# Expert order at the end of a mixture-of-experts stage: expert 30's down weights and products ahead of expert 31's gate and up

## The chip, the cores and the metric

One core of a Trainium2 chip runs the whole kernel. The metric is the device time of one execution in microseconds, the median of several runs. Engines: TensorE (PE, with its weight loads PEld), VectorE (DVE), ScalarE (ACT), GpSimd (POOL), SyncE (SP), and 16 DMA engines that all queues share.

## What is computed

One layer of a hybrid decoder over 512 prompt tokens and 64 sample tokens (576 rows of 1024), in float32. Three branches come first (gated MLP, RWKV, memory attention), then their merge, and then the part that matters here: a mixture of 32 experts in 4 groups. Each token picks one group and two experts in it.

```python
for gi in range(N_GROUPS):
    h = jax.nn.silu(jnp.einsum('nd,edf->nef', xt, e_wg[gi])) * jnp.einsum('nd,edf->nef', xt, e_wu[gi])
    out = out + jnp.einsum('nef,efd->nd', h * comb[:, gi, :, None], e_wd[gi])
...
h = h + hier_moe(rmsnorm(h, norm2_g), ...)
y = rmsnorm(h, final_g)
```

Each expert has gate and up weights of 1024 x 512 and down weights of 512 x 1024, 2 MB each, 6 MB per expert and 192 MB in all.

## The kernel before, in words

The experts run in turn, 0 to 31, each on a list of at most 64 tokens that the kernel made just before. Every engine has its own program, written out by hand as a Python loop over `e` from 0 to 32; the programs meet through counters (`Steps`), in which the order of the names given at the top (`pe_m`, `act_e`, `dve_e`, lines 556 to 562) must be the order in which the engine finishes them. `wait(engine, name)` waits until the step of that name is done.

- **Weights (SP, `moe_sp`).** `load(e, n, halves)` (line 571) moves gate (n = 0), up (1) or down (2) weights of expert `e` into slot (3e + n) mod 9, in halves of 1 MB (128 partitions x 2048 floats), each half with a semaphore of its own. The nine slots hold three experts. In round `e` of the loop from line 592, SP waits for the first gate and up products of expert `e - 3` ("gh"), loads the first halves of gate and up of `e`, does the same for the second halves ("gu"), and then waits for the down products of `e - 4` ("d") and loads the down weights of `e - 1`. All this goes through one queue, in that order.
- **Products (PE, `moe_pe`).** In round `e`: `gate_up(e)` (a first and a second half, each behind the semaphores of its weights; gate goes to PSUM partitions 64 to 127, up to 0 to 63), `turn_in(e + 1)` (transposes of the next expert's tokens), `down(e - 1)` (two halves), `turn_h(e)` (transposes of the hidden rows of `e`). So the down products of an expert run behind the gate and up products of the next.
- **ACT.** `sg` = SiLU of the gate sums (L823), and the copy of the transposed tokens into `xs` (L816).
- **DVE.** Round `e`: `h2` = `sg` times the up sums (step "h", L927), the copy of the output rows of `e - 1` from PSUM into `yo` ("y", L932), and the copy of the transposed hidden rows into `ht` (L937).
- **POOL.** Gathers each expert's tokens (L998) three experts ahead and scatters its output rows `yo` to memory (L1009) behind step "y".

When both counters of scattered rows are complete, SP loads the rows of both experts of each token (L612), DVE adds them to `h` (L960, L962), and the rows are normalised and stored. An `If` at the end of each engine's program handles lists of over 64 tokens; here none is that long.

In the trace, L628 and L629 are gate and up products (16 records of each per expert), L635 the down products (16), L754 and L781 the transposes, L574 the weight loads.

Of the kernel before, what the change touches and what calls it, by code (L numbers as in the profile page):

```python
# [50 lines left out]
EX = NG * NE  # L51
# [106 lines left out]
def build(nc, x_prompt, x_sample, state_rwkv_S, state_rwkv_shift, cache_mem_k, cache_mem_v, mem_prompt,  # L158
# [6 lines left out]
    with ctx:  # L165
# [15 lines left out]
        def sem(name):  # L181
            return ctx.enter_context(nc.semaphore(name))

        banks8 = ctx.enter_context(nc.psum_tensor("bank", [128, 8, 512], F32))
        psum = [banks8[:, b, :] for b in range(8)]
# [146 lines left out]
        h = sb("h", [128, 5, D], F32, h_at)  # L332
# [151 lines left out]
        def before_in_lane(c):  # L484
# [55 lines left out]
        scattered = [sem("scattered0"), sem("scattered1")]  # L540
# [13 lines left out]
        dve_t = Steps(sem("dve_t"), ["clear", "sumsq", "ms", "rstd", "lg", "dg", "sel", "places", "rows", "lists", "addr", "de", "c12", "tab"])  # L554
        pool_t = Steps(sem("pool_t"), ["far", "rows", "xg"])
        pe_m = Steps(sem("pe_m"), [x for e in range(EX + 1) for x in
                                   ([("t", 0)] if e == 0 else []) + ([("gh", e), ("gu", e)] if e < EX else []) + ([("t", e + 1)] if e + 1 < EX else [])
                                   + ([("d", e - 1)] if e else []) + ([("ht", e)] if e < EX else [])])
        act_e = Steps(sem("act_e"), [x for e in range(EX) for x in ([("xs", 0)] if e == 0 else []) + [("silu", e)]
                                     + ([("xs", e + 1)] if e + 1 < EX else [])])  # L560
        dve_e = Steps(sem("dve_e"), [x for e in range(EX + 1) for x in ([("h", e)] if e < EX else []) + ([("y", e - 1)] if e else [])
                                     + ([("ht", e)] if e < EX else [])])
        act_f = Steps(sem("act_f"), [x for t in range(5) for x in (("sq", t), ("root", t))])
        dve_f = Steps(sem("dve_f"), ["clear", ("sum", 0)] + [x for t in range(1, 5) for x in (("sum", t), ("inverse", t - 1), ("y", t - 1))]
# [4 lines left out]
        def moe_sp(sp):  # L569

            def load(e, n, halves=(0, 1)):
                slot = (3 * e + n) % NSLOT
                for f in halves:
                    sp.dma_start(slots[slot][:, 2048 * f:2048 * f + 2048], (wgu[n] if n < 2 else wdn)[e][:, f, :]).then_inc(eslot_loaded[slot][f], 16)  # L574

            for n in range(3):
                load(0, n)
            sp.dma_start(fgb[:, :], final_g.rearrange("(a d) -> a d", a=1).to_broadcast([128, D])).then_inc(fg_loaded, 16)
            sp.wait_ge(unit_used, len(units) - 1)
            for n in range(2):  # L580
                load(1, n)
            sp.wait_ge(unit_used, len(units))
            load(1, 2)
            load(2, 0)
            dve_t.wait(sp, "lg")
            sp.wait_ge(x2_stored, 80)
            load(2, 1)
            dve_t.wait(sp, "c12")
            for n in range(2):
                sp.wait_ge(gathered[n], 16)  # L590
            load(2, 2)
            for e in range(3, EX + 1):
                if e < EX:
                    for f in range(2):
                        pe_m.wait(sp, ("gu" if f else "gh", e - 3))
                        load(e, 0, (f,))
                        load(e, 1, (f,))
                if e > 3:
                    pe_m.wait(sp, ("d", e - 4))
                    load(e - 1, 2)  # L600
                if e == 10:
                    sp.wait_ge(listed, 160)
                    for p in (0, 64):
                        sp.dma_start(tab[p:p + 64, :, :], tab_d.rearrange("(j s e) a -> s j (e a)", j=SPAN, s=CAP))\
                            .then_inc(tab_loaded, 16)
            general_sp(sp)

            for n in range(2):
                sp.wait_ge(scattered[n], 16 * (EX // 2))
            for t, (t0, tn) in enumerate(TILES):  # L610
                for k in range(2):
                    sp.dma_start(yb[t][0:tn, D * k:D * k + D], y_d.rearrange("(n k) d -> n k d", k=2)[t0:t0 + tn, k, :])\  # L612
                        .then_inc(yb_loaded[t][k], 16)
            for t in range(4):
                dve_f.wait(sp, ("y", t))
                sp.dma_start(y_prompt[0, 128 * t:128 * t + 128, :], h[:, t, :]).then_inc(stored, 16)
            dve_f.wait(sp, ("y", 4))
            sp.dma_start(y_sample.rearrange("b t d -> (b t) d"), h[0:NS, 4, :]).then_inc(stored, 16)
            sp.wait_ge(stored, 16 * (6 + NB + 5))
# [109 lines left out]
        def moe_pe(pe):  # L729

            for n in (3, 4, 5):
                rows_step(pe, OUTS - 1, n)

            idle_products(pe, 7, 30)
            dve_t.wait(pe, "sel")
            places = psum[5][:, 0:6 * EX].rearrange("p (t e) -> p t e", e=EX)
            pe.matmul(places, before[:, :], sel[:, :, :], start=True, stop=False, skip_group_check=True)
            for o in range(5):
                mm = pe.matmul(places[:, o + 1:6, :], ones[:, :], sel[:, o, :].unsqueeze(1).to_broadcast([128, 5 - o, EX]),
                               start=False, stop=(o == 4), skip_group_check=True)  # L740
            pe_t.done(mm, "pos")
            idle_products(pe, 7, 6)
            dve_t.wait(pe, "rows")
            for n in range(10):
                tn = TILES[n % 5][1]
                for p in (0, 64):
                    mm = pe.matmul(psum[6][p:p + 64, 0:2 * EX], place1[0:tn, n, :], row1[0:tn, n, :, :], start=(n == 0), stop=(n == 9))
            pe_t.done(mm, "lists")
            idle_products(pe, 7, 28)

            def turn_in(e):
                pe.wait_ge(gathered[e % 2], 16 * (e // 2 + 1))
                for c in range(4):
                    mm = pe.transpose(psum[2][:, 128 * c:128 * c + 128], xg[e % 2][:, c:512:4], ident[:, :])  # L754
                pe_m.done(mm, ("t", e))

            def gate_up(e):
                act_e.wait(pe, ("xs", e))
                if e >= 2:
                    dve_e.wait(pe, ("h", e - 2))  # L760
                for f in range(2):
                    for n in range(2):
                        pe.wait_ge(eslot_loaded[(3 * e + n) % NSLOT][f], 16 * ((3 * e + n) // NSLOT + 1))
                    mm = expert_in(pe, psum[e % 2], xs[e % 2], slots[3 * e % NSLOT], slots[(3 * e + 1) % NSLOT], range(4 * f, 4 * f + 4))
                    pe_m.done(mm, ("gu" if f else "gh", e))

            def down(e):
                dve_e.wait(pe, ("ht", e))
                if e >= 2:
                    dve_e.wait(pe, ("y", e - 2))  # L770
                for f in range(2):
                    pe.wait_ge(eslot_loaded[(3 * e + 2) % NSLOT][f], 16 * ((3 * e + 2) // NSLOT + 1))
                    mm = expert_out(pe, psum[4 + e % 2], ht[e % 2], slots[(3 * e + 2) % NSLOT], range(2 * f, 2 * f + 2))
                pe_m.done(mm, ("d", e))

            def turn_h(e):
                dve_e.wait(pe, ("h", e))
                if e >= 1:
                    dve_e.wait(pe, ("ht", e - 1))
                for f in range(4):  # L780
                    mm = pe.transpose(psum[3][:, CAP * f:CAP * f + CAP], h2[:, 256 * (f // 2) + f % 2:256 * (f // 2) + 256:2], ident[0:CAP, 0:CAP])  # L781
                pe_m.done(mm, ("ht", e))

            turn_in(0)
            for e in range(EX + 1):
                if e < EX:
                    gate_up(e)
                if e + 1 < EX:
                    act_e.wait(pe, ("xs", e))
                    turn_in(e + 1)  # L790
                if e:
                    down(e - 1)
                if e < EX:
                    turn_h(e)
            general_pe(pe)
# [44 lines left out]
        def moe_dve(dve, seq):  # L840
# [78 lines left out]
            seq(dve.tensor_tensor(c12[:, 0, :], pg[:, 1, :], pg[:, 5, :], ALU.mult))  # L919
            dve_t.done(dve.tensor_tensor(c12[:, 1, :], c12[:, 0, :], pg[:, 3, :], ALU.mult), "c12")  # L920

            for e in range(EX + 1):
                if e < EX:
                    act_e.wait(dve, ("silu", e))
                    if e >= 1:
                        pe_m.wait(dve, ("ht", e - 1))
                    dve_e.done(dve.tensor_tensor(h2[:, :], sg[:, :], psum[e % 2][0:64, :], ALU.mult), ("h", e))  # L927
                if e:
                    pe_m.wait(dve, ("d", e - 1))
                    if e >= 3:  # L930
                        dve.wait_ge(scattered[(e - 1) % 2], 16 * ((e - 1) // 2))
                    dve_e.done(dve.tensor_copy(yo[(e - 1) % 2][:, :], psum[4 + (e - 1) % 2][:, :]), ("y", e - 1))  # L932
                if e < EX:
                    pe_m.wait(dve, ("ht", e))
                    if e >= 2:
# [1837 lines left out]
```

## Time and profile before

| | |
|---|---|
| time, median of 3 runs | 1372.13 us (1372.07 to 1373.95) |
| span of the profiled execution | 1372.3 us |
| PE busy | 1212.8 us, 88% |
| PEld busy | 898.1 us, 65% |
| DVE busy | 415.2 us, 30% |
| ACT busy | 328.7 us, 24% |
| POOL busy | 98.6 us, 7% |
| queue q1 (SP's and ACT's loads and stores) | 270.60 MB |
| queue q0 (POOL's gathers and scatters) | 9.46 MB |

The core is profiled on its own, and nothing is to be added to the span. A share of busy time is a mean over stages that differ: the branches and their projections fill the first 850 us, the experts the stretch from there to 1341 us, and the last stage the rest.

### The profile page before, as it was taken

What the parts mean: (1) busy time and instruction counts of PE and PEld (TensorE: products, weight loads), DVE (VectorE), ACT (ScalarE), POOL (GpSimd) and SP (SyncE); (2) the same over time, 40 slices, a digit from 0 to 9 for tenths busy, and PEclk for the clock granted to TensorE, in tenths of its full rate; (3) what the DMA queues carried; (4) which work ended last, traced back from release to release, by engine and by line L of the source; (5) the groups of instructions that cost most, each with busy time, mean ns of one, the idle gap of its engine ahead of it and who ended that gap; (6) DMA issues with size and microseconds to landing.
All of it is one profiled execution on the core that took longest, in us unless ns stands there. A gap on an engine that the chain in (4) does not pass through costs nothing.

```text
span 1372.3 us, 23959 instructions
## 1 busy us (share of the span) xinstructions
PE 1212.8 (88%) x10652; PEld 898.1 (65%) x10652; DVE 415.2 (30%) x712; ACT 328.7 (24%) x549; POOL 98.6 (7%) x141
## 2 busy tenths in 40 slices
PE   4999999999998889999999998999878887778880
PEld 4989998987878778999999878433323333233330
DVE  4336632334262353333333315111001010000115
ACT  5445332333222343232222313100001000000102
POOL 3000000000000000000000000123111111111100
PEclk8999999998999899999999999999999999999995
DMA  7110105000312363323323648999999999999986
GB/s 225 62 32 1 33 6 155 4 3 5 93 65 88 89 186 121 93 77 85 89 73 108 229 166 308 366 419 375 405 404 419 420 420 420 419 420 419 419 341 213
DMA packets 114786, 283.97 MB, mean 207 GB/s; under 512 B 25011, under 2 KB 72325, under 8 KB 90106
## 3 DMA queue, kind: packets, MB, share of 16 engines
q1 hardware_dynamic: 108586, 270.60, 52.9%
q0 software_dynamic: 5440, 9.46, 1.8%
q10 hardware_dynamic: 656, 2.36, 0.4%
q8 instruction: 85, 1.39, 0.4%
q14 instruction: 19, 0.16, 0.0%
HBM read 274.11 MB, written 15.61 MB: 211 GB/s over the span
## 4 chain that ended last, share of the span: by engine, by line
PE 65%; DMA 20%; DVE 7%; SPq 3%; ACT 2%; issue 2%; POOL 1%; POOLq 0%; DVEq 0%; ACTq 0%
DMA slot<-in_e_wu_dram 17%; PE bank L1299 7%; PE bank L628 7%; PE bank L1248 6%; PE bank L1250 6%; PE bank L1249 6%; PE bank L635 4%; SPq L574 3%; DMA slot<-in_e_wd_dram 2%; PE bank L1410 2%; PE bank L1412 2%; PE bank L1411 2%; PE bank L1474 2%; PE bank L1478 2%; PE bank L1476 1%
## 5 line engine op out<-in xcount | busy, mean ns | idle before, releaser
L628 PE MATMUL bank<-slot,xs 128*64 128x512 f32 x512 | 248.6, 635 | 69.5 <-DMA slot<-in_e_wu_dram 68.1
L629 PE MATMUL bank<-slot,xs 128*64 128x512 f32 x512 | 250.2, 637 | 0.5 <-issue 0.5
L628 PEld LDWEIGHTS bank<-slot,xs 128*64 128x64 f32 x512 | 69.7, 145 | 212.0 <-issue 210.6
L1248 PE MATMUL bank<-xnh,wh 128*128 128x256 f32 (+1 forms) x448 | 133.6, 298 | 0.5 <-ACT bt_ogm L2177 0.5
L1249 PE MATMUL bank<-xnl,wh 128*128 128x256 f32 (+1 forms) x448 | 133.3, 298 | 0.0
L1250 PE MATMUL bank<-xnh,low 128*128 128x256 f32 (+1 forms) x448 | 133.3, 297 | 0.0
L823 ACT ACTIVATE sg<-bank 64x512 f32<-64x512 f32 x32 | 19.0, 594 | 429.1 <-PE bank L629 429.1
L927 DVE TENSOR_TENSOR h<-sg,bank 64x512 f32<-64x512 f32 x32 | 21.7, 679 | 325.4 <-ACT sg L823 282.1
L2269 DVE TENSOR_TENSOR low<-ring,wh 128x1536 fp32r<-128x1536 f32 (+1 forms) x45 | 90.0, 2005 | 99.2 <-ACT wh L1930 89.6
L635 PE MATMUL bank<-slot,ht 128*64 128x512 f32 x512 | 117.3, 599 | 1.0 <-DVE ht L937 0.5
L1930 ACT ACTIVATE wh<-ring 128x1536 fp32r<-128x1536 f32 (+1 forms) x45 | 75.4, 1680 | 47.3 <-PE bank L1294 20.8
L1248 PEld LDWEIGHTS bank<-xnh,wh 128*128 128x128 f32 x448 | 85.7, 191 | 0.6 <-ACT bt_ogm L2177 0.6
L1249 PEld LDWEIGHTS bank<-xnl,wh 128*128 128x128 f32 x448 | 85.8, 192 | 0.0
L1250 PEld LDWEIGHTS bank<-xnh,low 128*128 128x128 f32 x448 | 85.8, 191 | 0.0
L635 PEld LDWEIGHTS bank<-slot,ht 128*64 128x64 f32 x512 | 34.0, 136 | 60.5 <-issue 50.0
L1410 PE MATMUL bank<-xnh,wh 128*128 128x256 f32 (+1 forms) x224 | 70.1, 313 | 3.8 <-DVE xnl L2288 3.8
L629 PEld LDWEIGHTS bank<-slot,xs 128*64 128x64 f32 x512 | 69.6, 144 | 0.7 <-issue 0.7
L1411 PE MATMUL bank<-xnl,wh 128*128 128x256 f32 (+1 forms) x224 | 68.2, 305 | 0.0
L1412 PE MATMUL bank<-xnh,low 128*128 128x256 f32 (+1 forms) x224 | 68.2, 305 | 0.0
L1474 PE MATMUL bank<-sx 64*64 64x64 f32 x672 | 58.5, 230 | 5.6 <-issue 3.2
L1009 POOL DMA_INDIRECT expert_outputs<-yo,il x32 | 32.1, 1004 | 388.5 <-DVE ht L937 384.4
L1474 PEld LDWEIGHTS bank<-sx 64*64 64x64 f32 x672 | 55.5, 142 | 6.9 <-issue 4.2
(483 smaller groups left out, 2280.2 us busy)
## 6 DMA issues: line engine op xcount, KB each, us to landing
slot<-in_e_wg_dram SPq DMA_DIRECT2D x64, 1024.0 KB, 28.2
slot<-in_e_wu_dram SPq DMA_DIRECT2D x64, 1024.0 KB, 27.8
slot<-in_e_wd_dram SPq DMA_DIRECT2D x64, 1024.0 KB, 28.2
ring<-in_w_in_dram SPq DMA_DIRECT2D x13, 1024.0 KB, 8.9
ring<-in_w_in_dram SPq DMA_DIRECT2D x24, 512.0 KB, 4.2
ring<-in_w_branch_dram SPq DMA_DIRECT2D x24, 256.0 KB, 4.6
kvs<-in_cache_mem_k_dram SPq DMA_DIRECT2D x8, 512.0 KB, 5.4
kvs<-in_cache_mem_v_dram SPq DMA_DIRECT2D x8, 512.0 KB, 4.1
```

Source lines behind the costliest of these rows:

```text
L628: pe.matmul(out[64:128, :], tok, wg[:, FF * k:FF * k + FF], start=(k == 0), stop=(k == KD - 1))
L629: mm = pe.matmul(out[0:64, :], tok, wu[:, FF * k:FF * k + FF], start=(k == 0), stop=(k == KD - 1))
L635: mm = pe.matmul(out[64 * c:64 * c + 64, :], hidden[:, f, :], wd[:, D * f + 512 * c:D * f + 512 * c + 512], start=(f == 0), stop=(f == 3))
L1248: pe.matmul(part, w_h, xh_(k, cols), start=(k == 0), stop=False)
L1249: pe.matmul(part, w_h, xl_(k, cols), start=False, stop=False)
L1250: mm = pe.matmul(part, w_l, xh_(k, cols), start=False, stop=(k == nk - 1))
L1299: mm = pe.matmul(bank[0:tn, :], x_, w_, start=a, stop=z_)
L1410: pe.matmul(part, whi[:, w_], xnh[:, k, cols], start=(k == 0), stop=False)
L1411: pe.matmul(part, whi[:, w_], xnl[:, k, cols], start=False, stop=False)
L1412: mm = pe.matmul(part, wlo[:, w_], xnh[:, k, cols], start=False, stop=(k == KD - 1))
L1474: mm = pe.matmul(head2(2 * a, q, b), t[q, 1, b, :], t[q, 2, b, :], start=True, stop=True)
L2269: dve.tensor_tensor(unit_low(u), unit_raw(u), unit_high(u).bitcast(F32), ALU.subtract)\
```

## The change

It changes the order at one place. Expert 30's down weights are loaded ahead of expert 31's gate and up weights, expert 30's down products run ahead of expert 31's gate and up products, and DVE copies the output rows of 30 ahead of making `h` of 31. The names of the steps are reordered to match. Nothing else moves: expert 31's down weights are the last load in both, and the experts up to 29 are as before. `rows_out` holds the former lines of step "y".

```diff
         pe_m = Steps(sem("pe_m"), [x for e in range(EX + 1) for x in
-                                   ([("t", 0)] if e == 0 else []) + ([("gh", e), ("gu", e)] if e < EX else []) + ([("t", e + 1)] if e + 1 < EX else [])
-                                   + ([("d", e - 1)] if e else []) + ([("ht", e)] if e < EX else [])])
+                                   ([("t", 0)] if e == 0 else []) + ([("d", e - 1)] if e == EX - 1 else [])
+                                   + ([("gh", e), ("gu", e)] if e < EX else []) + ([("t", e + 1)] if e + 1 < EX else [])
+                                   + ([("d", e - 1)] if e and e != EX - 1 else []) + ([("ht", e)] if e < EX else [])])
...
             for e in range(3, EX + 1):
+                if e == EX - 1:
+                    pe_m.wait(sp, ("d", e - 4))
+                    load(e - 1, 2)
                 if e < EX:
                     for f in range(2):
                         pe_m.wait(sp, ("gu" if f else "gh", e - 3))
                         load(e, 0, (f,))
                         load(e, 1, (f,))
-                if e > 3:
+                if e > 3 and e != EX - 1:
                     pe_m.wait(sp, ("d", e - 4))
                     load(e - 1, 2)
...
             for e in range(EX + 1):
+                if e == EX - 1:
+                    down(e - 1)
                 if e < EX:
                     gate_up(e)
                 if e + 1 < EX:
                     act_e.wait(pe, ("xs", e))
                     turn_in(e + 1)
-                if e:
+                if e and e != EX - 1:
                     down(e - 1)
                 if e < EX:
                     turn_h(e)
...
+            def rows_out(e):
+                pe_m.wait(dve, ("d", e))
+                if e >= 2:
+                    dve.wait_ge(scattered[e % 2], 16 * (e // 2))
+                dve_e.done(dve.tensor_copy(yo[e % 2][:, :], psum[4 + e % 2][:, :]), ("y", e))
+
             for e in range(EX + 1):
+                if e == EX - 1:
+                    rows_out(e - 1)
                 if e < EX:
                     act_e.wait(dve, ("silu", e))
                     if e >= 1:
                         pe_m.wait(dve, ("ht", e - 1))
                     dve_e.done(dve.tensor_tensor(h2[:, :], sg[:, :], psum[e % 2][0:64, :], ALU.mult), ("h", e))
-                if e:
-                    pe_m.wait(dve, ("d", e - 1))
-                    if e >= 3:
-                        dve.wait_ge(scattered[(e - 1) % 2], 16 * ((e - 1) // 2))
-                    dve_e.done(dve.tensor_copy(yo[(e - 1) % 2][:, :], psum[4 + (e - 1) % 2][:, :]), ("y", e - 1))
+                if e and e != EX - 1:
+                    rows_out(e - 1)
```

## Rows read from the trace of the kernel before

**Rows 1.** Chain of waits from 1250 us on: start us, us, what.
```profile
1300.86 27.34 DMA slot<-in_e_wu_dram
1328.21 0.14 issue
1328.34 0.61 PE bank L628
...
1331.99 3.43 PE bank L635 x16
1335.43 0.63 PE bank L781 x4
...
1336.09 0.43 DVE ht L937
...
1336.56 3.68 PE bank L635 x16
1340.27 0.70 DVE yo L932
...
1341.73 2.61 DMA expert_outputs<-yo,il
```

**Rows 2.** Stretches: length; PE, PEld, DVE, ACT, POOL busy; PEclk; DMA share; GB/s.
```profile
1330.00:1340.00 10.00, 9.48 (x46) 3.47 (x42) 1.70 (x3) 1.88 (x2) 0.98 (x1) 1.00 0.24 99
```

**Rows 3.** Timeline of the SP queue, short stretches: start us, us, instruction.
```profile
1289.15 7.23 SPq L574 DMA_DIRECT2D slot<-in_e_wg_dram  x1
...
1305.21 2.14 SPq L574 DMA_DIRECT2D slot<-in_e_wd_dram  x1
...
1309.89 0.43 SPq L574 DMA_DIRECT2D slot<-in_e_wd_dram  x1
```

**Rows 4.** Line L574: time to landing of the issues at 1305.21 and 1309.89.
```profile
DMA to landing us min/median/max: 27.9/27.9/27.9
...
DMA to landing us min/median/max: 28.2/28.2/28.2
```

**Rows 5.** Timeline, all engines: start us, us, instruction, idle before and releaser.
```profile
1244.89 0.61 PE L628 MATMUL bank<-slot,xs 128*64 128x512 f32 x1 [1.91 <-DMA slot<-in_e_wu_dram]
...
1289.49 0.69 DVE L932 COPY yo<-bank 128x512 f32<-128x512 f32 x1 [2.97 <-PE bank L635]
...
1307.78 0.61 PE L628 MATMUL bank<-slot,xs 128*64 128x512 f32 x1 [2.09 <-DMA slot<-in_e_wu_dram]
...
1321.85 0.42 DVE L937 COPY ht<-bank 128x256 f32<-128x256 f32 x1
...
1323.03 0.61 PE L628 MATMUL bank<-slot,xs 128*64 128x512 f32 x1 [1.22 <-DMA slot<-in_e_wu_dram]
...
1332.03 0.59 ACT L823 ACTIVATE sg<-bank 64x512 f32<-64x512 f32 x1 [13.79 <-PE bank L629]
...
1332.66 0.68 DVE L927 TENSOR_TENSOR h<-sg,bank 64x512 f32<-64x512 f32 x1 [10.38 <-ACT sg L823]
...
1338.14 0.34 PEld L635 LDWEIGHTS bank<-slot,ht 128*64 128x64 f32 x4 [0.52 <-DMA slot<-in_e_wd_dram]
```

**Rows 6.** DMA queues in 1306:1322, then 1336.5:1340: packets, MB, share of 16 engines.
```profile
q0 software_dynamic: 80, 0.13, 2.1%
...
q0 software_dynamic: 80, 0.07, 5.9%
```

**Rows 7.** Stretches from the start of five experts' first halves, columns as in rows 2.
```profile
1229.00:1232.50 3.50, 3.50 (x16) 1.22 (x16) 0.00 (x0) 0.00 (x0) 1.35 (x2) 1.00 1.02 422
...
1260.50:1264.00 3.50, 3.50 (x12) 1.29 (x14) 0.00 (x0) 0.00 (x0) 1.14 (x2) 0.61 0.99 411
...
1291.90:1295.40 3.50, 3.50 (x10) 1.31 (x12) 0.00 (x0) 0.00 (x0) 1.10 (x2) 0.52 0.98 408
1307.80:1311.30 3.50, 3.50 (x12) 1.42 (x14) 0.00 (x0) 0.00 (x0) 0.00 (x0) 0.68 1.01 419
1323.00:1326.50 3.50, 3.47 (x16) 1.26 (x16) 0.00 (x0) 0.00 (x0) 0.70 (x1) 1.00 0.98 408
```

More of the change, by code:

```diff
@@ L556, in build @@
         pe_m = Steps(sem("pe_m"), [x for e in range(EX + 1) for x in
-                                   ([("t", 0)] if e == 0 else []) + ([("gh", e), ("gu", e)] if e < EX else []) + ([("t", e + 1)] if e + 1 < EX else [])
-                                   + ([("d", e - 1)] if e else []) + ([("ht", e)] if e < EX else [])])
+                                   ([("t", 0)] if e == 0 else []) + ([("d", e - 1)] if e == EX - 1 else [])
+                                   + ([("gh", e), ("gu", e)] if e < EX else []) + ([("t", e + 1)] if e + 1 < EX else [])
+                                   + ([("d", e - 1)] if e and e != EX - 1 else []) + ([("ht", e)] if e < EX else [])])
         act_e = Steps(sem("act_e"), [x for e in range(EX) for x in ([("xs", 0)] if e == 0 else []) + [("silu", e)]
                                      + ([("xs", e + 1)] if e + 1 < EX else [])])
-        dve_e = Steps(sem("dve_e"), [x for e in range(EX + 1) for x in ([("h", e)] if e < EX else []) + ([("y", e - 1)] if e else [])
+        dve_e = Steps(sem("dve_e"), [x for e in range(EX + 1) for x in ([("y", e - 1)] if e == EX - 1 else [])
+                                     + ([("h", e)] if e < EX else []) + ([("y", e - 1)] if e and e != EX - 1 else [])
                                      + ([("ht", e)] if e < EX else [])])
```

## Prediction

> **What bounds the kernel now.** I read the page's chain and DMA sections first, then the chain of waits over the last 120 us, then the SP queue there, then the timeline of the last 50 us engine by engine.
>
> The experts' phase is paced by their weights: six 1 MB loads per expert, one stream, and the 16 DMA engines are busy without a break until about 1326 us. After that the stream runs dry unevenly: from 1330 to 1340 us the mean share is 0.24 [rows 2], yet the last load lands only at 1338.1 us. A load counts as landed when its last DMA engine is done, so what matters is the landing of each load and not the mean share.
>
> The chain at the end reads [rows 1]: the second half of expert 31's up weights is issued at 1300.86 us and lands 27.34 us later, at 1328.20. From there TensorE sets the pace: the second half of gate and up products of expert 31 (1328.34 to 1331.99), the down products of expert 30 (3.43 us), the transposes of expert 31 (0.63), the copy to `ht` (0.43), the down products of expert 31 (3.68), the copy `yo`, the scatter, and then the last stage, which runs from the scatter to the end of the span. So the end of the kernel hangs on one landing and on what TensorE still has to do after it.
>
> A second arm ends almost level with it. The last load, the second half of expert 31's down weights, is issued at 1309.89 us and takes 28.2 us [rows 3, 4]: it lands at 1338.09. The weight load of TensorE waited 0.52 us for just that [rows 5]. Whatever is reordered ahead of it, the last four product pairs of expert 31's down step can't start before 1338.1 us, so the stream leaves no room for a gain beyond about 0.1 us.
>
> **The change part by part.** Number the last eight loads by their place in the queue. Before: places 1 to 4 are gate and up of expert 31 (both first halves, then both second halves), 5 and 6 down of expert 30, 7 and 8 down of expert 31. After: 1 and 2 are down of expert 30, 3 to 6 gate and up of expert 31, 7 and 8 are unchanged. All are 1 MB with the same tile shape (128 rows of 2048 floats), so I let places keep their landing times. Known from the trace: place 2 lands at about 1322.9 us (the product that starts at 1323.03 waited for it [rows 5], less 0.14 of issue), place 4 at 1328.20 [rows 1], place 6 at 1305.21 + 27.9 = 1333.11 [rows 3, 4], place 8 at 1338.09.
>
> *SP queue.* The load of expert 30's down weights passes four loads. It needs the down products of expert 27, whose end shows in the `yo` copy at 1289.49 us [rows 5]. SP now issues place 1 at 1289.15 [rows 3]; it would wait 0.34 us there, and the four loads of expert 31 are queued behind that wait. Cost zero: the issue at 1289.15 is held 7.23 us by a full queue, and the loads ahead of it still need some 28 us to land. Without that cover it would be 0.34 us on all eight places. The semaphores for places 3 to 6 were signalled earlier than expert 27's down products, and place 7 is issued as before.
>
> *Down products of expert 30.* Their input `ht` of expert 30 is started on DVE at 1321.85 and takes 0.42 us [rows 5]. The first half of the weights (place 1) lies a place ahead of 1322.9, the second half at it, so the 3.7 us of products run from about 1322.3 to 1326.0, in time that TensorE now spends on expert 31's first half or waiting. DVE's copy `yo` of expert 30 and POOL's scatter follow right behind, off the path. That DVE takes this copy ahead of `h` of expert 31 costs nothing, as `h` then comes 10 us later.
>
> *Gate and up of expert 31.* First halves: places 3 and 4, so they start at 1328.34 and end at 1331.99, as long as the second half took before. Second halves: places 5 and 6, landing at 1333.11, start 1333.25. Compared with the start at 1328.34 the critical start is late by 4.91 us. This is the main term.
>
> *What follows.* Before, from that start to the end of the last products: 1340.27 - 1328.34 = 11.93 us [rows 1]. After: products 3.65, then SiLU 0.59 and the product `h` 0.68, which stood under expert 30's down products before [rows 5] and are now bare, then transposes 0.63, `ht` 0.43, down products 3.68 (both their weight halves have landed by 1338.09, before they start), and seven hand-overs of about 0.04 us, 0.29 [rows 1]: 9.95 us. So 3.43 us of down products leave the chain and 1.4 us of SiLU and `h` enter it; the saving is 11.93 - 9.95 = 1.98 us.
>
> *Scatter of expert 30.* It moves from 1336.95 us to about 1327.5, into the stream ahead of place 6. Its bytes then compete with the weights: in 1336.5 to 1340 us software packets took 5.9% of 3.5 us, 0.21 us; in 1306 to 1322 the scatter before it took 2.1% of 16 us, 0.34 us [rows 6]. The bounds are 0 (it falls on DMA engines that are ahead) and 0.34; I take 0.2, its own row. The Trainium skill, DMA: Bandwidth & Descriptors (Issuing engines are not separate DMA queues), says that transfers started by different engines run on the same 16 DMA engines and interleave; by that rule it costs its bytes, 0.2 to 0.3, and by the other reading nothing, and the sum would be 3.1 or 2.9.
>
> *Last stage.* It needs both scatters, and expert 31's is the later in both kernels: `yo` end to scatter issue to the loads of the outputs repeats unchanged [rows 1]. ScalarE's table load behind the last SiLU moves with it and is not needed for another 10 us. Cost zero.
>
> Sum: +4.91 - 1.98 + 0.2 = +3.1 us. The profiled span is 1372.3 us and the median of the runs 1372.13, so nothing lies around the span and the profiled execution is 0.2 above the median. Against its own span the sum gives 1375.4, against the median 1372.13 + 3.13 = 1375.3, which I take.
>
> **The rivals.** (a) TensorE's clock falls in the new chain. Of the seven starts of an expert from 1229 to 1323 us, three ran below full clock: mean grants of 0.61, 0.52 and 0.68 over 3.5 us, the others 1.00 [rows 7]. Ahead of each start stand transposes (0.7 us) and a wait for the weights: 2.09 us for the start at 1307.78, which fell, and 1.91 for that at 1244.89, which didn't [rows 5]. At 1328 us and after, the grant stays at 1.00 in the kernel before, because TensorE hardly stops. The new chain has 2.3 us of waiting ahead of 1328.34, 1.3 ahead of 1333.25, and 1.4 + 0.7 + 0.5 us without real products ahead of the last down products. A grant of 0.52 over 3.5 us takes 3.5 x 0.48 = 1.7 us. If it strikes the first half of expert 31 it hides in the wait of 1.3 and costs 0.4; if it strikes the last down products (or the second half), all 1.7: 1375.3 + 1.7 = 1377.0. For it: three in seven with nearly the same gap. Against it: the wait ahead of the last down products is broken into shorter pieces (1.4 and 0.5 us, with the transposes between). Chance 0.30. The Trainium skill, TensorE: Matmul & The Clock Gate (Part 1: The HAM clock gate), describes the same thing: idling lets the engine fall to half its 2.4 GHz, and activity brings it back. By that rule the change is worse than its sum, since it turns steady work at the end into bursts; the trace agrees that the two levels are 1.0 and 0.5, and its rows show that not each gap of 2 us brings the fall.
>
> (b) Not slower: the order doesn't reach the critical landing. This would be so if the uneven end of the stream, where most DMA engines are already idle, let places 5 and 6 land early once the down load ahead of them is gone: below a landing of 1328.2 + 1.98 = 1330.2 us for expert 31's second halves the shorter chain wins, and the kernel ends at the second arm, place 8 at 1338.09 plus half a down step: 1372.1. Against it: place 5 to 6 to 8 came at 2.5 us per load throughout, whichever weights they carried. It would take 2.9 us. Chance 0.08, and 0.02 of it for a measurable gain, as place 8 holds the end.
>
> (c) The change doesn't do what it says: the down products of expert 30 don't finish before 1328.2 and stay in the chain between gate and up halves. They would have to start 2.2 us late or more, by place 1 or 2 landing late. It would push the first half back: the wait of 1.3 us takes most of it, 1376 at most. Chance 0.05.
>
> **How the numbers follow.** The forecast's own case has 0.57: +2.6 to +3.5 us, that is 1374.7 to 1375.7, from the scatter (0 to 0.34), the clock striking only the first half (0.4) and landings that differ by some tenths. (a) 0.30, 1376.4 to 1377.3. (b) 0.08, (c) 0.05. The range runs from 1374.2 to 1377.3 and leaves out (b) and the tips. What a measurement of this kernel can tell from no change is about 0.2%, 2.7 us; the forecast lies just above, so some of its own case (0.15) falls within. Slower 0.77, same 0.21, faster 0.02.
>
> **What would show it.** In the profile after: the down products of expert 30 ending near 1326, before any product of expert 31; the second halves of gate and up of expert 31 landing and starting at 1333.1 to 1333.5, after a wait of TensorE of some 1.3 us; the bare row SiLU, `h`, transposes, `ht` in the chain; the last down products from 1339.5 to 1343.2 with no wait for their weights; the rest of the kernel shifted by 3.1 us. A start before 1332 would refute the rule of places, a last product pair over 0.43 us apart would be (a), and a stall of SP before 1289.5 that starves the stream would make the SP step wrong.

## Result, and the profile after

| | before | after |
|---|---|---|
| time, median of 22 runs each | 1371.63 us | 1374.30 us |
| ratio, 95% interval | | 1.0027 (1.0016 to 1.0039) |
| span of the profiled execution | 1372.3 us | 1380.6 us |
| landing of place 4 to the end of the last `yo` | 12.75 us | 17.60 us |
| of that, places 4 to 6 | 4.93 us | 5.24 us |

The change makes the kernel slower by 0.27%, 3.7 us by the ratio and 2.7 by the medians. By its interval the cost lies between 2.2 and 5.4 us, so the time alone doesn't tell the forecast sum of 3.1 us from one with a fall of the clock (4.8); the traces must. One of the 22 runs of before took 1580.52 us; it is in the median, which it moves by 0.02 us, and not in the ratio, which is taken from runs in the fast state alone. The other runs of either kernel spread over several us too (those of after from 1370.04 to 1382.30), so one profiled span says little. That of after, from the slowest of its 22 runs, is 8.3 us above that of before, and 3.67 us of this were there before the change has any part: the last load ahead of place 1, which is the same in both kernels, lands at 1321.60 us in place of 1317.93, and place 4 then at 1331.88 in place of 1328.21. I therefore compare the last stretch, from the landing of place 4 on. A landing is the last increment of that load's semaphore in the trace; the first product behind it starts 0.14 us later.

The timeline of the kernel after (start us, us, instruction, idle before and what ended it):

```profile
1332.02 0.61 PE L633 MATMUL bank<-slot,xs 128*64 128x512 f32 x1 [2.37 <-DMA slot<-in_e_wu_dram]
...
1337.26 0.61 PE L633 MATMUL bank<-slot,xs 128*64 128x512 f32 x1
...
1340.95 0.59 ACT L830 ACTIVATE sg<-bank 64x512 f32<-64x512 f32 x1 [19.04 <-PE bank L634]
1341.57 0.68 DVE L942 TENSOR_TENSOR h<-sg,bank 64x512 f32<-64x512 f32 x1 [11.18 <-ACT sg L830]
...
1342.31 0.69 PE L786 MATMUL bank<-ident,h 64*128 64x64 f32 x4 [1.40 <-DVE h L942]
1343.04 0.42 DVE L949 COPY ht<-bank 128x256 f32<-128x256 f32 x1 [0.78 <-PE bank L786]
...
1343.52 5.23 PE L640 MATMUL bank<-slot,ht 128*64 128x512 f32 x16 [0.52 <-DVE ht L949]
...
1348.79 0.69 DVE L933 COPY yo<-bank 128x512 f32<-128x512 f32 x1 [5.33 <-PE bank L640]
```

Against [rows 1, 5]: expert 31's first half now starts behind place 4 and its second half 5.24 us later, SiLU and `h` stand bare between the products and the transposes, and nothing waits for the last down weights. The down products take 5.23 us where they took 3.65, because TensorE's granted clock fell to its lower level for part of them. The stretches of the kernel after, in the columns of [rows 2] (the granted clock is the third number from the end):

```profile
1326.00:1329.60 3.60, 3.60 (x16) 1.05 (x16) 0.00 (x0) 0.00 (x0) 0.98 (x1) 1.00 1.00 415
...
1333.00:1337.00 4.00, 4.00 (x14) 1.28 (x10) 0.00 (x0) 0.00 (x0) 0.00 (x0) 0.57 0.54 222
1337.30:1340.90 3.60, 3.60 (x18) 1.18 (x16) 0.00 (x0) 0.00 (x0) 0.00 (x0) 1.00 0.14 59
1343.50:1347.00 3.50, 3.48 (x10) 1.15 (x12) 0.00 (x0) 1.01 (x1) 0.00 (x0) 0.54 0.02 5
```

Expert 30's down products (1326.0 to 1329.6) are out of the way 2.37 us before place 4 is used. Two falls to the lower level follow: one in expert 31's first half, one in the last down products. In the kernel before, the last down products ran at full clock:

```profile
1336.60:1340.20 3.60, 3.60 (x16) 1.02 (x16) 0.00 (x0) 0.00 (x0) 0.98 (x1) 1.00 0.07 26
```

The difference in this stretch, 17.60 - 12.75 = 4.85 us, splits into +5.25 (start of the second half), -1.98 (the chain behind it) and +1.58 (the lower clock in the down products).

### The profile page after: what moved, and what is told of

It is laid out like the page before. It is cut to its first block, busy times and chain, and to the rows that moved or that the text cites. A ratio compares the mean times of both kernels' runs of the same rounds, so it can differ in the third digit from the quotient of the medians.

```text
span 1380.6 us, 23959 instructions
## 1 busy us (share of the span) xinstructions
PE 1221.7 (88%) x10652; PEld 902.3 (65%) x10652; DVE 415.6 (30%) x712; ACT 328.5 (24%) x549; POOL 98.3 (7%) x141
## 4 chain that ended last, share of the span: by engine, by line
PE 62%; DMA 23%; DVE 7%; SPq 3%; ACT 2%; issue 1%; POOL 1%; POOLq 0%; DVEq 0%; ACTq 0%
DMA slot<-in_e_wu_dram 19%; PE bank L1311 7%; PE bank L633 6%; PE bank L1260 6%; PE bank L1261 6%; PE bank L1262 6%; SPq L576 3%; PE bank L640 3%; DMA slot<-in_e_wd_dram 2%; PE bank L1422 2%; PE bank L1423 2%; PE bank L1424 2%; PE bank L1486 2%; PE bank L1490 2%; PE bank L1488 1%
## 5 line engine op out<-in xcount | busy, mean ns | idle before, releaser
L633 PE MATMUL bank<-slot,xs 128*64 128x512 f32 x512 | 252.0, 642 | 67.8 <-DMA slot<-in_e_wu_dram 66.7
L634 PE MATMUL bank<-slot,xs 128*64 128x512 f32 x512 | 253.3, 644 | 0.0
```

What stands on the lines that cost most here:

```text
L633: pe.matmul(out[64:128, :], tok, wg[:, FF * k:FF * k + FF], start=(k == 0), stop=(k == KD - 1))
L634: mm = pe.matmul(out[0:64, :], tok, wu[:, FF * k:FF * k + FF], start=(k == 0), stop=(k == KD - 1))
```

## Experiments

All times from place 4 below run to the end of the last `yo` copy; the landings come from the semaphores of each trace. The ratio is taken over several runs; the other columns, in us, are from one profiled execution per kernel.

| kernel | ratio to before (95%) | places 4 to 6 | place 4 to `yo` | last landing to `yo` | last down products |
|---|---|---|---|---|---|
| before | | 4.93 | 12.75 | 2.86 | 3.65 |
| after | 1.0027 (1.0016 to 1.0039) | 5.24 | 17.60 | 7.40 | 5.23 |
| e1, loads only | 1.0036 (1.0017 to 1.0054) | 4.94 | 18.89 | 8.99 | 3.65 |
| e2, products only | 1.0073 (1.0051 to 1.0095) | 4.92 | 21.58 | 11.69 | 3.65 |
| e3, after, filled too long | 1.0033 (1.0016 to 1.0050) | 5.24 | 19.14 | 8.95 | 3.65 |
| e4, after again | 1.0017 (1.0001 to 1.0034) | 5.24 | 16.03 | 5.83 | 3.65 |
| e5, after, scatter held | one run, 1378.19 us | 4.94 | 17.43 | 7.52 | 5.35 |
| e6, after, filled | 1.0030 (1.0010 to 1.0050) | 5.26 | 16.10 | 5.89 | 3.65 |
| e7, half the change | 0.9999 (0.9985 to 1.0013) | 4.92 | 13.48 | 3.59 | 3.65 |
| e8, gates earlier | 1.0000 (0.9984 to 1.0017) | | 12.57 | 2.29 | 3.65 |

**The loads alone.**

```diff
             for e in range(3, EX + 1):
+                if e == EX - 1:
+                    pe_m.wait(sp, ("d", e - 4))
+                    load(e - 1, 2)
...
-                if e > 3:
+                if e > 3 and e != EX - 1:
```

> Only the loads are reordered (expert 30's down weights ahead of expert 31's gate and up weights); the products keep the order of before. The measure besides the time is the stretch from the start of the first product behind place 4 of the last eight loads to the end of the last yo copy: 12.62 us before, 17.47 in the profile after. Theory of places: expert 31's second gate and up halves now land two places later, 4.9 us, and everything behind them (products, expert 30's down products, transposes, ht, last down products: 11.9 us) is as before, so the stretch is 17.4 us and the time 4.8 us above before. Rival, the landing doesn't bind (the end is held by the last load): stretch 12.6 us, time as before.

From the first product of expert 31 to the last `yo` it took 18.76 us (1325.54 to 1344.30) where 17.4 were forecast. The rows say where the rest is, first the timeline and then the stretches:

```profile
1325.54 1.08 PE L631 MATMUL bank<-slot,xs 128*64 128x512 f32 x1 [6.52 <-DMA slot<-in_e_wu_dram]
```

```profile
1325.50:1329.00 3.50, 3.46 (x9) 1.15 (x11) 0.00 (x0) 0.00 (x0) 0.00 (x0) 0.50 0.79 328
1329.00:1330.90 1.90, 1.90 (x8) 0.73 (x6) 0.00 (x0) 0.00 (x0) 0.00 (x0) 0.50 0.39 164
```

TensorE had waited 6.5 us, and its clock stayed at the lower level for 5.4 us, past the landing of place 6 at 1330.35. The gate and up products end at 1335.34, 4.99 us behind that landing, where 0.14 + 3.65 = 3.79 would do at full clock: 1.2 us of clock. What remains, 18.89 - 1.20 - 12.75 = 4.94 us, is exactly places 4 to 6. The landing term holds, and the last load doesn't bind: it lands 9.0 us before the last `yo` is done. The ratio gives 4.9 us, the medians 4.1.

**The products alone.** The changed kernel with SP's loop of the kernel before:

```diff
             for e in range(3, EX + 1):
-                if e == EX - 1:
-                    pe_m.wait(sp, ("d", e - 4))
-                    load(e - 1, 2)
...
-                if e > 3 and e != EX - 1:
+                if e > 3:
```

> Only the products and copies are reordered (expert 30's down products ahead of expert 31's gate and up); the loads keep the order of before. Theory of places: TensorE sits until place 6 (4.9 us behind place 4) for expert 30's second down half, and then has all 7.3 us of expert 31's gate and up products, bare SiLU and h, transposes, ht and 3.7 us of down products ahead: the last products end 8.3 us later than before, time +8 us, up to +10 with a fall of the clock. Rival, that TensorE has slack at the end and only the loads' order matters: time within 1 us of before.

```profile
1325.08 5.12 PE L637 MATMUL bank<-slot,ht 128*64 128x512 f32 x16 [8.97 <-DMA slot<-in_e_wd_dram]
...
1339.69 3.65 PE L637 MATMUL bank<-slot,ht 128*64 128x512 f32 x16 [0.52 <-DVE ht L946]
```

TensorE sits 8.97 us for expert 30's down weights while expert 31's gate and up weights lie there, and everything of expert 31 follows: 21.58 us from place 4, 8.8 more than before where 8.3 were forecast; by the ratio 10 us, by the medians 9.0. After this wait too the clock was low, and expert 30's down products take 5.12 us. TensorE has no slack at the end; here the order of the products must follow the order of the landings. Moving the loads alone cost 4.9 us and the products alone 10, so the change is only as cheap as it is because it moves both.

**The clock.** First the changed kernel with idle products in the waits of TensorE:

```diff
                 if e == EX - 1:
                     down(e - 1)
+                    idle_products(pe, 7, 16)
...
+                if e == EX - 1:
+                    idle_products(pe, 7, 11)
                 if e < EX:
                     turn_h(e)
+                if e == EX - 1:
+                    idle_products(pe, 7, 3)
```

and 8 more between the two halves of expert 31's gate and up.

> The changed kernel with idle products (128 x 128 with constants, into a PSUM bank that nobody reads) in the four waits of TensorE's new chain: 16 ahead of expert 31's first half, 8 between the halves, 11 under SiLU and h, 3 under ht. Theory: the granted clock stays at 1.00 through the last 15 us; the stretch from place 4 to the last yo copy is 15.5 to 15.8 us (12.62 + 4.91 - 1.98, plus 0 to 0.2 for the scatter) against 17.47 in the profile after; time 3.0 us above before. Rival, that the fall of the clock is the whole loss: stretch 12.6 us and the time of before. Rival, that the fall has nothing to do with waiting: the stretch stays at up to 17.4 and the grant falls all the same.

```profile
1322.39 3.84 PE L628 MATMUL bank<-before,ones 128*128 128x128 f32 x32
...
1329.74 2.05 PE L628 MATMUL bank<-before,ones 128*128 128x128 f32 x16
...
1335.31 2.72 PE L628 MATMUL bank<-before,ones 128*128 128x128 f32 x22
```

Each idle product is two passes of 0.117 us, not one, so the fillers ran 3.84 us in a wait of 2.4 and 2.72 in one of 1.4. They held the clock at 1.00 and delayed the real products by more than that: 19.14 us where 15.5 to 15.8 were forecast. This run tells nothing of the clock's share. With 9, 4, 5 and 2 idle products in the same places:

> The changed kernel with fewer idle products in the four waits: 9, 4, 5 and 2, about 0.23 us each by the run before, so that they fit into 2.4, 1.3, 1.4 and 0.5 us. Theory: the grant stays at 1.00 to the last product, no wait is overfilled, and from the landing of place 4 to the end of the last yo copy it takes 16.0 to 16.1 us, 3.3 above the 12.75 of before; over the runs a few tenths less than the changed kernel. Rival, that idle products don't hold the clock: up to 17.7.

```profile
1333.19 0.61 PE L633 MATMUL bank<-slot,xs 128*64 128x512 f32 x1 [0.52 <-DMA slot<-in_e_wu_dram]
```

```profile
1325.40:1343.20 17.80, 16.82 (x92) 8.82 (x92) 1.79 (x4) 1.88 (x2) 0.98 (x1) 1.00 0.41 168
```

The grant is 1.00 over the whole end, the second half still starts on its landing (0.52 us of wait are left), and the stretch is 16.10 us. The changed kernel once more, without fillers:

> The changed kernel once more, for a second look at its end beside the others. Theory: the stretch from place 4 to the last yo copy is between 15.5 us (no fall of the clock) and 17.4 (a fall in the last down products and one in expert 31's first half); time 3 to 4.5 us above before. Rival, that the changed kernel always loses the clock there: 17.4 us again.

```profile
1329.50:1333.00 3.50, 3.44 (x10) 1.18 (x12) 0.00 (x0) 0.00 (x0) 0.20 (x1) 0.52 0.75 311
...
1341.00:1344.70 3.70, 3.64 (x16) 1.06 (x16) 0.00 (x1) 1.05 (x1) 0.00 (x0) 1.00 0.02 4
```

Here the clock fell in expert 31's first half only, and the stretch is 16.03 us, no longer than with a full clock: a fall there is hidden, since the second half's weights land 5.24 us behind the first's and the slow half needs no more. A fall in the last down products isn't hidden: 17.60 in the first profile of this kernel, above. So with the clock up the change costs 16.03 - 12.75 = 3.28 us, and 1.6 to 1.7 more in an execution where the last down products are struck. The idle products hold the clock in the one execution profiled, but over the runs (ratio 1.0030) they are not measurably better than the changed kernel (1.0027 and 1.0017). These intervals are wider than 1.6 us, so the clock's share is known from the traces alone: none of the 3.28 us in e4, 1.6 of 4.85 in the first profile.

**The scatter of expert 30.**

```diff
                 dve_e.wait(pool, ("y", e))
+                if e == EX - 2:
+                    pe_m.wait(pool, ("gu", EX - 1))
                 pool.indirect_dma_start(y_rows, ...)
```

> The changed kernel, with POOL's scatter of expert 30's rows held until expert 31's gate and up products are done, so that its bytes come behind place 6 as they did before. Theory: places 4 to 6 take 5.24 us where this scatter runs between them (three kernels) and 4.92 where it doesn't (three kernels); here they take 4.92 again, and the stretch from the landing of place 4 to the end of the last yo copy is 15.7 us plus what the clock takes (0 to 1.7), against 16.03 with the scatter early and the last down products at full clock. Rival, the 0.32 us come from the changed order of the loads themselves: 5.24 again.

```profile
1328.24 0.61 PE L633 MATMUL bank<-slot,xs 128*64 128x512 f32 x1 [2.34 <-DMA slot<-in_e_wu_dram]
...
1333.18 0.61 PE L633 MATMUL bank<-slot,xs 128*64 128x512 f32 x1 [1.29 <-DMA slot<-in_e_wu_dram]
...
1337.68 0.99 POOL L1023 DMA_INDIRECT expert_outputs<-yo,il  x1 [14.08 <-PE bank L634]
...
1339.44 5.35 PE L640 MATMUL bank<-slot,ht 128*64 128x512 f32 x16 [0.52 <-DVE ht L949]
```

With the scatter at 1337.68, behind place 6, the two halves are 4.94 us apart again. So the 0.3 us between 5.24 and 4.94 is the scatter's traffic ahead of place 6. This is one execution, but the four with the scatter in between have 5.24 to 5.26, and the trace of before says the same. There the scatter of expert 29 starts as follows, its packets run from 1325.6 to 1328.8 us, and place 4 lands 2.83 us behind place 3, where the places around it are 2.44 to 2.49 apart:

```profile
1322.71 0.99 POOL L1009 DMA_INDIRECT expert_outputs<-yo,il  x1 [15.12 <-DVE ht L937]
```

In after the same step from place 3 to 4 takes 2.83 us (the scatter of 29), and that from 5 to 6 takes 2.79 (the scatter of 30). The last down products were struck by the clock once more (5.35 in place of 3.65); without that, 17.43 - 1.70 = 15.73 us, as forecast.

**Half of the change.** Only the first half of expert 30's down weights and products is put ahead:

```diff
+                if e == EX - 1:
+                    pe_m.wait(sp, ("d", e - 4))
+                    load(e - 1, 2, (0,))
                 if e < EX:
                     for f in range(2):
                         ...
+                if e == EX - 1:
+                    load(e - 1, 2, (1,))
...
+                if e == EX - 1:
+                    down(e - 1, (0,))
                 if e < EX:
                     gate_up(e)
...
                 if e:
-                    down(e - 1)
+                    down(e - 1, (1,) if e == EX - 1 else (0, 1))
```

> Half of the change: only the first half of expert 30's down weights and products goes ahead of expert 31's gate and up, the second half stays behind them. Theory of places: expert 31's last gate and up weights land one place later (2.45 us), and 1.8 us of down products leave the chain behind them while the other 1.8 us still cover SiLU and h: 12.75 + 2.45 - 1.75 = 13.45 us from place 4 to the end of the last yo copy, 0.7 above before; time within 0.1% of before if the clock holds. Rival, the loss is in proportion to what is moved: half of 3.3, 14.4 us.

```profile
1329.32 0.61 PE L633 MATMUL bank<-slot,xs 128*64 128x512 f32 x1 [1.61 <-DMA slot<-in_e_wu_dram]
...
1332.78 1.92 PE L640 MATMUL bank<-slot,ht 128*64 128x512 f32 x8
...
1333.64 0.68 DVE L942 TENSOR_TENSOR h<-sg,bank 64x512 f32<-64x512 f32 x1 [12.81 <-ACT sg L832]
...
1335.83 3.65 PE L640 MATMUL bank<-slot,ht 128*64 128x512 f32 x16 [0.52 <-DVE ht L949]
```

13.48 us from place 4 against 13.45 forecast, and a time that can't be told from before. The cost isn't in proportion: 0.7 us for half, 3.3 for the whole. The half that stays behind still covers SiLU and `h` (they end at 1334.32, within the eight down products that end at 1334.69), and TensorE's other 1.8 us have left the chain at the price of one place of 2.45. The rival, a loss in proportion (14.4 us), is out.

**The opposite direction.** From the kernel before: expert 31's gate and up loads ahead of expert 29's down load, its products ahead of expert 29's down products, and the last 1 MB in two loads.

```diff
+                if e == EX - 1:
+                    load(e - 2, 2)
...
+                    for k in range(2):
+                        sp.dma_start(slots[slot][:, 2048 + 1024 * k:3072 + 1024 * k], wdn[e - 1][:, 1, 1024 * k:1024 * k + 1024])\
+                            .then_inc(last_quarter if k else eslot_loaded[slot][1], 16)
...
+                if e == EX - 2:
+                    gate_up(e + 1)
```

> The opposite direction, from the kernel before: expert 31's gate and up weights and products go ahead of expert 29's down weights and products, and the last 1 MB load is split in two with a semaphore for each quarter. Theory: behind the last load only one quarter of the down products is left (0.9 us) and yo; the end is held by the stream alone, 1.7 us from the last landing to the end of the last yo copy against 2.86 before, if the clock holds through more and shorter bursts (up to 0.9 more where it doesn't): 11.6 us from place 4, time 1.1 us or 0.1% below before. Rival, TensorE's chain holds the end in any order: 2.9 us or more from the last landing, no gain.

```profile
1324.36 0.61 PE L639 MATMUL bank<-slot,xs 128*64 128x512 f32 x1 [1.09 <-DMA slot<-in_e_wu_dram]
...
1327.81 3.63 PE L646 MATMUL bank<-slot,ht 128*64 128x512 f32 x16
...
1332.58 3.65 PE L646 MATMUL bank<-slot,ht 128*64 128x512 f32 x16 [0.52 <-DVE ht L953]
...
1337.37 3.65 PE L646 MATMUL bank<-slot,ht 128*64 128x512 f32 x16 [0.52 <-DVE ht L953]
...
1341.07 0.69 DVE L948 COPY yo<-bank 128x512 f32<-128x512 f32 x1 [3.76 <-PE bank L646]
```

No gain: 1.0000, and 12.57 us from place 4 where 11.6 were forecast. From 1324.36 us on, TensorE has gate and up products of expert 31, three down steps and two steps of transposes, with only the short hand-overs of 0.52 us between, 16.7 us of work; the last quarter lands at 1339.47 and costs no time, as the last down products take 3.65 us in all. The end is 2.29 us behind the last landing, not 1.7. The run changes the order and the last load at once, so it doesn't price the two apart. The theory put too little weight on TensorE's own work here, and the rival was half right: its cause and its "no gain", not its 2.9 us. None of the versions beats the kernel before by a measurable amount.

## Why the prediction was right, and where two of its steps were off

- **The landing by place** (+4.91 us): right. Places 4 to 6 are 4.92 to 4.94 us apart in the five kernels in which no scatter runs between them (before, e1, e2, e5, e7), whichever weights they carry; e1, which changes nothing else, costs just that once its clock is taken out. The step is no general rule, though: with a scatter among them two neighbouring loads are 2.8 us apart and not 2.5.
- **What leaves and enters the chain** (-1.98): right, to 0.01 us. After: 1348.74 (end of the last products) - 1337.26 = 11.48, less 1.58 of clock, is 9.90; before 1340.22 - 1328.34 = 11.88. e7 fits the two parts: with half of the products moved and the cover kept, 13.48 us where 13.45 follow from them.
- **The scatter** (0.2, bounds 0 and 0.34): the direction right, the size too small: 0.3 us, by e5. I took the row of the scatter in its quiet place (0.21) rather than that of a scatter in the full stream (0.34), and it was to move into the full stream: the second was the nearer row. The prediction's own landings held the price as well: from place 2 (1322.9) to place 4 (1328.2), with expert 29's scatter in between, it is 5.3 us, and from place 4 to 6, without one, 4.9. The Trainium skill, DMA: Bandwidth & Descriptors (Issuing engines are not separate DMA queues), says that transfers started by different engines interleave on the same 16 DMA engines; the trace agrees, with 5.24 us against 4.94 (e5).
- **SP's wait for expert 27's down products** (0.34, hidden): right. In the trace after, place 1 is issued at 1293.1, and the issue is held 6.90 us where it was 7.23 [rows 3]: the queue was full, and the wait took its place. Place 1 lands 3.67 us later than in before, and so does the load ahead of it, so nothing was lost.

```profile
L576 SPq DMA_DIRECT2D slot<-in_e_wd_dram x1: 6904/6904/6904, 1293.1 to 1293.1; - x1
```

- **Expert 30's down products off the path**: right; they end 2.37 us ahead of expert 31's start.
- **The last stage unchanged**: right within the scatter of executions; from the last `yo` to the end of the span it took 31.4 us before and 30.9 to 31.5 in the others. ScalarE's table load ends 5.9 us ahead of ScalarE's next instruction in before, and 5.6 in after; the 10 us of the prediction were too many, but it stays covered.
- **The sum**, +3.1 us: the chain with a full clock measures +3.28 in the trace (e4), and the time +2.7 us by the medians and +3.7 by the ratio. Rival (a), the fall of the clock, struck the last down products in the first profile of after and in e5, and not in e4; its price of 1.7 us in the last down products measured 1.58 and 1.70. The likeliest case and this rival are both in the runs, as the clock falls in some executions and not in others; I can't give its rate, since three profiled executions are too few. Where it strikes the first half I had put 0.4 us; it cost nothing, as the wait for place 6 had grown by the scatter's 0.3.
- **The level**: I wrote that nothing lies around the span. The runs after list both, and the time is 1.7 to 1.9 us above the span in each (1382.3 and 1380.6 in the profiled execution). So the profiled execution of before was one of some 1374.0 us, 1.9 above the median, and not 0.2. This moves no term of the difference.
- **Rival (b)**, a landing that the order doesn't reach, is excluded by e1; **(c)** by the row of expert 30's down products, which end at 1329.65 us, ahead of place 4.

## What to carry to other kernels

At the end of a stream of loads, write down the landing of each place and the work that must still follow it; a reorder costs the places that the critical load moves back, less the work that leaves the chain behind it, plus what that work had covered. Here two places of 2.45 us were paid to take 3.4 us of products away, and with them went the cover of 1.4 us of SiLU and product, so even the products removed didn't pay. Half of the move was nearly free, because the other half kept the cover. A chain that is made of short bursts also put TensorE's clock at risk: it fell in the last down products in two of the three unfilled executions profiled, at 1.6 to 1.7 us each. And a small transfer that moves into the stream ahead of a critical load has a price of its own, 0.3 us here.

## What was not expected

Moving a small scatter (80 packets, about 0.1 MB) ahead of the critical load shifted its landing by 0.3 us, though the mean share of the DMA engines was only 0.5 to 0.7 there. The semaphores show why the mean says so little: the 16 increments of place 6 in before are spread from 1321.1 to 1333.1 us, each about 2.5 us behind the matching one of place 5, and the product waits for the last. I read them as one from each DMA engine: the engines are then up to 12 us apart, the last one sets the landing, and the scatter delays it by its packets on that engine. No row here names the engine of a packet, so this isn't shown.

In e8 the two quarter loads at the end took 2.84 us together (1336.63 to 1339.47) where one load of the same bytes took 2.49 before (1335.61 to 1338.10). This isn't shown to be the price of the splitting. The order of e8 also put expert 29's scatter later than in before:

```profile
1332.97 0.98 POOL L1025 DMA_INDIRECT expert_outputs<-yo,il  x1 [24.05 <-DVE ht L953]
```

Its last 15 packets, six of them of 0.16 us each, start between 1337.1 and 1338.1 us. The first quarter lands 1.63 us behind the load ahead of it (1338.26), and the second only 1.21 behind the first, which is half of 2.49. The excess of 0.35 us is what one scatter costs elsewhere, so the scatter is the likelier cause; no run has one without the other.
